# First inner norm of a hybrid encoder layer: three projection units run their first token half on amp*x, and 1/rms and the shift are put in afterwards

## The edit

While the last down products of the first feed-forward block run, ScalarE and VectorE make hi and lo parts of `amp*x` for the first 320 tokens (`ahead_hi`, `ahead_lo`), with the shift as two extra columns. `project_three` takes the place of `project_two`: TensorE runs the first token half of the first three units on these, with the sums of squares (`square_sums`) behind the first unit and the spreading of 1/rms (`spread_rstd`) behind the second; then it runs the last tile, and the second token half of the three units on h as before. When h is done, ScalarE copies the first halves out of PSUM, VectorE multiplies them by 1/rms per token, and ScalarE adds the shift's product. The convolution's history and the bias table come one unit later, on TensorE and on VectorE. `amp` and `gate` of the later norms are made earlier.

```diff
@@ -135,6 +135,7 @@
 SPLIT = 3 * P
 SS_FIRST = (KD - 4) * 5 + 4 * 3
 WHOLE = KD - 4
+AHEAD_W = HALF + 2
 LAST_TURN = 2 * KD - WHOLE - 1
 Y_ACT = WHOLE * P
 Y_SQUARES = SS_FIRST + 2 + 2 * (LAST_TURN - KD)
...
@@ -226,6 +227,7 @@
         ss_tok = keep("ss_tok", [P, 2, NT])
         table_in = keep("table_in", [P, 4])
         w_raw = keep("w_raw", [P, RAW, KD, P])
+        shift_col = keep("shift_col", [P, 4])
 
         def cst(name):
             at, w = CONST_AT[name]
...
@@ -286,6 +288,8 @@
                                   ("b12_hi", [P, KH, HALF], F32R), ("b12_lo", [P, KH, HALF], F32R)])[1:]
         y_out, gain_row, ss_part, r_last = phase([("y_out", [P, NT, D], F32), ("gain_row", [P, D], F32), ("ss_part", [P, NT, KD], F32),
                                                   ("r_last", [P, NT - 3], F32)])
+        (xh_hi, xh_lo) = phase([("ahead_of_xh", [P, 2 * KD * TOK + 2 * HL * KD * P + KH * 7 * HALF - 2 * KD * AHEAD_W], F32),
+                                ("xh_hi", [P, KD, AHEAD_W], F32R), ("xh_lo", [P, KD, AHEAD_W], F32R)])[1:]
         w_hi_half = w_hi[:].rearrange("p a (h k) n -> p (a h) k n", h=2)
         w_lo_half = w_lo[:].rearrange("p a (h k) n -> p (a h) k n", h=2)
         sq_of, std_of, ts_of = (None, sq[:], sq2), (None, std[:], std2), (ts, ts, ts2)
...
@@ -320,6 +324,7 @@
 
             return bank[step % 2][:, 0:n * GROUP]
 
+        xh_hi_done, xh_lo_done, xh_used, XH0 = first_in[0], first_in[1], first_in[2], 32
         raw_sems = [raw_in[0], raw_in[1], x_in_done, c_rows_in]
         RAW1, RAW2 = len(LOADS[0]) // 4, len(LOADS[0]) // 4 + (U_FFN2 - U_IN) // 2
         sums_done, combined, v1_done = turned, placed, act_first
...
@@ -377,6 +382,22 @@
                 at = SEQ
             act.wait_ge(x_done, x_base + m + 1)
             act.activation(sq_of[n][:, m % 2, at:TOK], x_t[:, m, at:TOK], ACT.Square).then_inc(sq_done, 1)
+
+        def ahead_hi(act, n, m):
+
+            act.activation(xh_hi[:, m, 0:HALF], x_t[:, m, 0:HALF], ACT.Copy, scale=amp[:, n, m, 0:1]).then_inc(xh_hi_done, 1)
+
+        def ahead_lo(dve, n, m):
+
+            dve.wait_ge(xh_hi_done, XH0 + m + 2)
+            dve.scalar_tensor_tensor(out=xh_lo[:, m, 0:HALF], in0=x_t[:, m, 0:HALF], scalar=amp[:, n, m, 0:1],
+                                     in1=xh_hi[:, m, 0:HALF].bitcast(F32), op0=ALU.mult, op1=ALU.subtract).then_inc(xh_lo_done, 1)
+
+        def shifts_of(n):
+            return mod[:, 3 * n * KD:3 * n * KD + KD, 0:2]
+
+        def ahead_banks(i):
+            return [pair[i][:, b] for b in range(2)] if i < 2 else [bank[0][:], bank[1][:]]
 
         def act_std(act, n):
 
...
@@ -436,9 +457,18 @@
                 act.wait_ge(hp_done, g + 1)
                 act.wait_ge(hs_done, g + 1)
                 act.activation(h_hi[:, m, at:TOK], h32[:, g % 2, at:TOK], ACT.Copy).then_inc(h_hi_done, 1)
+            act.wait_ge(xh_used, XH0 + 3)
+            for i in range(3):
+                act.activation(shift_col[:, i:i + 1], ahead_banks(i)[0][:, HALF:HALF + 1], ACT.Copy)
+                act.activation(ahead_out(i), ahead_banks(i)[0][:, 0:HALF], ACT.Copy).then_inc(xh_hi_done, 1)
+            for i in range(3):
+                act.wait_ge(xh_lo_done, XH0 + KD + 2 + i)
+                ins = act.activation(ahead_out(i), ahead_out(i), ACT.Identity, bias=shift_col[:, i:i + 1])
+            ins.then_inc(xh_hi_done, 1)
 
         def dve_modulate(dve):
             n = 1
+            ahead_lo(dve, n, KD - 1)
             norm_rstd(dve, n)
 
             def lo(m):
...
@@ -460,6 +490,9 @@
                 if m >= 1:
                     lo(m - 1)
             lo(KD - 1)
+            for i in range(3):
+                dve.wait_ge(xh_hi_done, XH0 + KD + 2 + i)
+                dve.tensor_tensor(ahead_out(i), ahead_out(i), bank[2][:, P:P + HALF], ALU.mult).then_inc(xh_lo_done, 1)
 
         def pool_modulate(pool):
             n = 1
...
@@ -1044,6 +1077,10 @@
                             split_hi(act, U_IN + part - (KD - AHEAD))
                         if not first and part == 1:
                             load_table(act, 3, ACT.Sqrt)
+                        if first and part == 0:
+                            act.wait_ge(tables_done, tables_at(1) + 1)
+                            act.wait_ge(unit_done, DONE0 + end_of["up", NF - 1, "a22"])
+                            act.activation(xh_hi[:, :, HALF:], shifts_of(1), ACT.Copy).then_inc(xh_hi_done, 1)
                         if part >= 1:
                             after(part - 1)
                 if first:
...
@@ -1085,6 +1122,12 @@
                     if kind == "down" and last_up is not None:
                         keep_rows_lo(last_up, (0, 1))
                         last_up = None
+                    if first and kind == "down" and (j, part) == (len(chunks) - 1, 0):
+                        for n_norm in range(1, 3):
+                            dve_amp(dve, n_norm)
+                            dve_gate(dve, n_norm)
+                        dve.wait_ge(xh_hi_done, XH0 + 1)
+                        dve.tensor_tensor(xh_lo[:, :, HALF:], shifts_of(1), xh_hi[:, :, HALF:].bitcast(F32), ALU.subtract).then_inc(xh_lo_done, 1)
                     if kind != "up":
                         split = split_to(split, splits_by(n_, NEAR_LO))
                     if kind == "unit":
...
@@ -1106,6 +1149,8 @@
                             add_first(dve, part, X0 + KD * j + part, DONE0 + end_of[item[:3]])
                         else:
                             add_to_x(dve, n, part, part, X0 + KD * j + part, DONE0 + end_of[item[:3]])
+                        if first and j == len(chunks) - 1 and part:
+                            ahead_lo(dve, 1, part - 1)
                     elif part == "s2":
                         dve.wait_ge(unit_done, done_at(j, "s2"))
                         dve.wait_ge(v1_done, V10 + j - JOB0 + 1)
...
@@ -1347,6 +1392,10 @@
          e_in, e_out, rn, g_end, e_end, m_scale, k_scale, q_var, o_ss, o_std, o_r, mx, l_min, l_sum, l_inv, iw_s, zz, z_abs, a_row, dt_row) = allt[:n_l]
         (x_conv, conv_acc, ik_t, score, relu_s, w_sel, v_f, pick) = allt[n_l:]
         iq_t = aq_t
+
+        def ahead_out(i):
+            return iq_t[:, i, 0:HALF]
+
         sums_t = hist_t[:].rearrange("p m c -> p (m c)")[:, 0:NT * GROUP]
 
         (ik_raw, ik_tb, iq_two) = phase(over_hw + first + [
...
@@ -1579,6 +1628,7 @@
         def mix_pool(pool):
 
             pool.wait_ge(h_lo_done, T_LO + 2 * KD)
+            pool.wait_ge(xh_used, XH0 + 3)
             pool.dma_start(conv_rows[:], a["state_conv"][0].rearrange("b w c -> (b w) c")).then_inc(S["mix_in"], 16)
             pool.dma_start(one_hot[:], a["one_hot"]).then_inc(S["mix_in"], 16)
             pool.dma_start(rel_w[:], a["rel_bias"]).then_inc(S["mix_in"], 16)
...
@@ -1726,6 +1776,12 @@
                         act.wait_ge(S["dots"], N_DOTS)
                         act.wait_ge(S["iqz"], 2)
                     dst = {"iq": iq_t, "gz": gz_t, "aq": aq_t, "ak": ak_t}[kind][:, i] if kind != "ik" else ik_t[:]
+                    if v < 3:
+                        act.wait_ge(xh_hi_done, XH0 + KD + 5)
+                        link(act.activation(dst[:, HALF:], ahead_banks(v)[1][:, 0:HALF], ACT.Copy))
+                        act.sem_inc(S["evac"], 1)
+                        act.sem_inc(pair_free[p], 1)
+                        continue
                     link(act.activation(dst.rearrange("p (a b) -> p a b", a=2), pair[p][:, :, 0:HALF],
                                         ACT.Silu if kind == "gz" else ACT.Copy, scale=AD ** -0.5 if kind == "aq" else 1.0))
                     act.sem_inc(S["evac"], 1)
...
@@ -2166,10 +2222,10 @@
                     if v and IN_UNITS[v - 1][0] == "g":
                         dve.wait_ge(lo_done, u + AHEAD + 2)
                     split_ahead(split_lo, dve, u)
-                if v == 1:
+                if v == 2:
                     conv_history()
                     table_half(0)
-                if v == 2:
+                if v == 3:
                     table_half(1)
                 if (kind, i) == ("tm", 2):
 
...
@@ -2556,8 +2612,8 @@
 
             return (0, 1) if n == 1 else (n,) if 2 <= n < 2 * GH else ()
 
-        def mix_pe(pe, project, project_two, project_mixed):
-            project_two(U_IN, (h_hi, h_lo), h_lo_done, T_LO + KD)
+        def mix_pe(pe, project, project_three, project_mixed):
+            project_three(U_IN)
             pe.wait_ge(rows_in, 8 * 16)
 
             def conv_rows_and_table(part):
...
@@ -2597,12 +2653,13 @@
                 u = U_IN + v
                 if (kind, i) == ("tm", 0):
                     by_tokens(u)
-                elif v >= 2 and kind != "tm":
+                elif v >= 3 and kind != "tm":
                     project(u, 0, (h_hi, h_lo))
-                if v == 2:
+                if v == 3:
+                    pe.wait_ge(S["evac"], 3)
                     for part in range(4):
```

(78 more changed lines are left out.)

## The computation

```python
def trunk_layer(x, c, past, ...):
    mod = jax.nn.silu(c) @ w_mod + b_mod
    sh1, sc1, gt1, sh2, sc2, gt2, sh3, sc3, gt3 = jnp.split(mod, N_MOD, axis=-1)
    x = x + 0.5 * gt1[:, None, :] * swiglu(modulate(rms_norm(x, norm_ffn1), sh1, sc1),
                                            ffn1_w_gate, ffn1_w_up, ffn1_w_down)
    m, new_state = hybrid_mixer(modulate(rms_norm(x, norm_mix), sh2, sc2), past,
                                w_in, w_out, rel_bias, conv_w, a_log, dt_bias, gnorm_w)
    x = x + gt2[:, None, :] * m
    ...

def hybrid_mixer(h, past, w_in, ...):
    ... = jnp.split(h @ w_in, offs, axis=-1)      # aq ak av iq ik iw gq gk gv gz gb ga
```

## Where the time went without the edit

| | us |
|---|---|
| median of 3 runs | 1442.89 (1442.38 to 1443.02) |
| the profiled execution's own time | 1444.95 |
| its span | 1443.2 |
| TensorE busy | 1395.7 (97%) |
| VectorE busy | 895.2 (62%) |
| ScalarE busy | 565.5 (39%) |
| GpSimd busy | 390.9 (27%) |

### One profiled run, no edit

One profiled execution on the slowest core, in us unless ns is written; L12 is line 12 of the kernel. 1 busy time (PEld: TensorE's weight loads), 2 busy tenths in 40 slices (PEclk: granted clock), 3 DMA queues, 4 the chain that ended last, 5 costly groups with the idle time before them and its releaser, 6 DMA issues. The chain is left out here.

```text
span 1443.2 us, 28711 instructions
## 1 busy us (share of the span) xinstructions
PE 1395.7 (97%) x11607; PEld 1311.9 (91%) x11611; DVE 895.2 (62%) x1665; ACT 565.5 (39%) x1127; POOL 390.9 (27%) x353
## 2 busy tenths in 40 slices
PE   5999999999999999999999999898999999999998
PEld 4999999999999989989897667798999999999997
DVE  5546764576477561567967886745567458744864
ACT  5432431342243352554326435524443134413444
POOL 1602421330252251342002221024541234203500
PEclk9999999999999999999999999998999999999999
DMA  9544355445443323322206022241224123331231
GB/s 340 163 132 146 124 166 151 146 150 172 126 139 112 109 62 73 104 61 58 74 22 150 17 80 67 63 130 45 59 59 132 45 59 89 105 101 45 73 103 73
DMA packets 207945, 148.77 MB, mean 103 GB/s; under 512 B 21195, under 2 KB 191468, under 8 KB 207816
## 3 DMA queue, kind: packets, MB, share of 16 engines
q1 hardware_dynamic: 204648, 137.54, 32.1%
q0 software_dynamic: 3168, 9.42, 2.4%
HBM read 139.99 MB, written 6.95 MB: 102 GB/s over the span
## 5 line engine op out<-in xcount | busy, mean ns | idle before, releaser
L1174 PE MATMUL pair<-b_hi,w_hi 128*128 128x320 f32 x720 | 224.3, 311 | 0.0
L1174 PE MATMUL pair<-b_hi,w_lo 128*128 128x320 f32 x720 | 222.5, 309 | 0.0
L1174 PE MATMUL pair<-b_lo,w_hi 128*128 128x320 f32 x720 | 222.4, 309 | 0.0
L1287 PE MATMUL pair<-act_hi,w_hi 128*128 128x320 f32 x656 | 150.8, 311 | 0.0
L1287 PE MATMUL pair<-act_lo,w_hi 128*128 128x320 f32 x656 | 149.5, 309 | 0.0
L1287 PE MATMUL pair<-act_hi,w_lo 128*128 128x320 f32 x656 | 149.4, 309 | 0.0
L559 DVE SCALAR_TENSOR_TENSOR x_t<-pair,gate,x_t 128x320 f32<-128x320 f32 x120 | 52.5, 479 | 155.3 <-PE pair L1287 129.8
L671 ACT ACTIVATE w_hi<-sums_a 128x512 fp32r<-128x512 f32 x72 | 45.1, 626 | 246.6 <-POOL sums_a L705 129.4
L1174 PEld LDWEIGHTS pair<-b_hi,w_hi 128*128 128x128 f32 x720 | 135.1, 188 | 7.0 <-issue 4.5
L1055 DVE TENSOR_TENSOR uvw<-pair,uvw 128x320 f32<-128x320 f32 (+1 forms) x126 | 67.6, 537 | 115.5 <-PE pair L1174 115.4
L1174 PEld LDWEIGHTS pair<-b_lo,w_hi 128*128 128x128 f32 x720 | 135.2, 188 | 0.0
(11 more groups left out here) (499 smaller groups left out, 3219.1 us busy)
## 6 DMA issues: line engine op xcount, KB each, us to landing
w_mod_raw<-w_mod SPq DMA_DIRECT2D x28, 1024.0 KB, 5.9
w_raw<-ffn_w_gate SPq DMA_DIRECT2D x40, 512.0 KB, 3.9
raw_more<-ffn_w_up SPq DMA_DIRECT2D x40, 512.0 KB, 3.8
w_raw<-w_in SPq DMA_DIRECT2D x22, 512.0 KB, 3.8
w_raw<-ffn_w_down SPq DMA_DIRECT2D x16, 384.0 KB, 3.6
raw_more<-ffn_w_down SPq DMA_DIRECT2D x16, 384.0 KB, 3.5
w_mod_a<-w_mod SPq DMA_DIRECT2D x4, 1024.0 KB, 11.7
w_mod_b<-w_mod SPq DMA_DIRECT2D x4, 1024.0 KB, 11.6
```

The costliest lines, as they stand in the source:

```text
L1174: mm = pe.matmul(job_bank(j, BANK_OF[part]), w[:, at, kk], mv[:, kk, s], start=(kk == 0 and v == 0 and part in FIRST_OF_BANK), stop=(kk == ...
L1287: mm = pe.matmul(pair[part % 2][:, b, 0:HALF], w[:, slot, k], mv[:, k, b * HALF:(b + 1) * HALF], start=(k == 0 and v == 0), stop=(k == n - ...
```

## A guess before measuring

The prediction took TensorE to wait on the h chain at the first inner norm, then on late-split weights. Later start +0.3, table copy +1.6 and clock +1.4 sum to +3.3 us; likeliest 1446.0 us, range 1440.5 to 1449.0.

## Timing with the edit

Run time stayed within half a per cent, up by 0.3%.

The changed kernel takes 1447.34 us (median of 8 runs, 1444.81 to 1450.63); the kernel before, run beside it, takes 1442.89 us. The ratio is 1.003 with a 95% interval of 1.0021 to 1.004: slower by 4.45 us. The profiled execution of the changed kernel took 1450.63 us, span 1448.8 us, and is the longest of the eight, so the losses that are read from it add up to more than the difference of the medians.

What follows compares the result with a forecast made beforehand.

Steps and rivals of the forecast that it cites:

- the hole is filled and the three units end 3.4 us earlier: Around the first inner norm: 63 first-half products fill TensorE's idle stretch; three units end at about 535.9, not 539.33.
- 1/rms comes 4.9 us late: At the first inner norm: 42 products and both sums of squares precede its spreading, starting near 516.6 instead of 511.69.
- the fourth unit waits 3.7 us for its weights: At the fourth unit: weights, split only after the h chain, come at 539.6; TensorE idles 3.7 us, starts 0.3 late.
- the token projection loses 1.6 us to the table's copy: Before the token projection: its last split comes behind a table copy that waits for TensorE, 0.4 + 1.2 us.
- The clock, at 1.4 us: Behind TensorE's long idle stretch: the clock may halve again, costing 2.1 us, counted at two in three as 1.4.
- The strongest way to the other side: Late split hidden, clock stays up, the 3.4 us remain: 1439.5 us; faster by over 0.2% was given 0.15.

## Looking back

### Why the prediction was right, and where it was mis-sized

The main cause of the measured outcome: running three units' first halves ahead did shorten the hole at the norm, but ScalarE and VectorE then released the fourth unit and the token projection (the three units done by tokens) too late. TensorE stood for 3.43 us and 1.70 us there, and lost about 1.6 us more behind each at the lower clock. With only the order of ScalarE's and VectorE's programs mended at these two places, the same change took 1439.60 us, 0.9981 (0.9972 to 0.999) of the kernel before, which took 1443.58 us beside it; the change as made is at 1.003.

- **That the hole is filled and the three units end 3.4 us earlier: right.** They ended 29.3 us behind the last down product in the changed kernel's profile, against 31.3 before. What is missing is the clock, which was at its lower level for a stretch behind the sums of squares and cost 1.5 us there. In the profile of the kernel with only the last weights split before the table's copy it stayed up there, and the units ended 27.8 us behind (533.42 - 505.61), 3.5 us earlier than before.
- **That 1/rms comes 4.9 us late, because 42 products and the sums stand before its spreading: right, as a fact, but it is not the loss in itself.** In the execution with the clock up it came 4.8 us later than before (8.47 us behind the down products against 3.69), and 6.3 us in that of the changed kernel. (The prediction put the 42 products at 6.2 us; at the 0.143 us each that it names they are 6.0, and with the clock up they took 6.3.) With both orders mended it was 10.0 us behind in the profiled execution, as late as ever, and the token projection still started 47.79 us behind the down products, against 47.81 before.
- **That the fourth unit waits 3.7 us for its weights, and so starts 0.3 us late: the size was right (3.43 us), the releaser only half.** With the clock up behind the sums of squares TensorE started the unit 31.39 us behind the down products, 0.1 us after the point at which it had left the first three units in the kernel before (31.33), and in the changed kernel's profile 1.6 us after it (32.91). The weights were there at 538.06, near the end of the wait; what came last was ScalarE's copy out of the second unit's bank, which ended at 538.60 because it stood behind the split of the fifth unit's weights. The prediction had not seen that the bank is freed so late. With these weights split early and the banks emptied first the wait was 1.74 us.
- **That the token projection loses 1.6 us to the table's copy: right.** It waited 1.70 us. Moving the table alone, in the kernel before, made the same wait and cost 2.9 us (ratio 1.002, 1.001 to 1.003), the fall of the clock behind it included.
- **The clock, at 1.4 us, was the mis-sized term.** It was put down for the fourth unit alone. The profile of the changed kernel shows 1.6 us lost there, as much again behind the wait at the token projection, and 1.5 us behind the sums of squares, this last only in some executions. So the sum of +0.3 (the fourth unit's later start), + 1.6 (the token projection's wait) and + 1.4 (the clock) = +3.3 us became +1.6 (1.5 of it the clock behind the sums of squares) + 1.7 + 3.2 = +6.5 us in the changed kernel's longest execution. The median difference of 4.45 us is less. That fits executions that do not have every fall, but no run shows how often each comes, so it is not shown that this is why the median lies nearer the forecast than the profile does.
- **The strongest way to the other side, that the late release is hidden, the clock stays up and the 3.4 us remain (1439.5 us), did not come with the change as made.** It came near with the two late releases mended: 1439.60 us, by the ratio 2.7 us less than the kernel before. In the profiled execution of that kernel, its slowest of ten, the clock was up at both places and down behind the sums of squares.

### What to carry to other kernels

When work is moved ahead of a norm to fill a hole, the chain behind it starts later, and everything that the other engines do after that chain starts later with it: look in each engine's program for the next things that the busy engine needs (split weights, an emptied bank), and put those before the chain, or ahead of the copies that nobody waits for. When a step is moved one unit back so that it stays in step, check what stands behind it in the same program; here a copy of 0.48 us that waits for TensorE held up the weights that TensorE wanted next. Price a wait of TensorE with the slower stretch behind it: here a wait of 1.70 us, made alone, cost 2.9 us. And before the difference of two profiles is put down to a change, count from the same instruction in both and look at the clock in the code that the change leaves alone: here 1.1 us of it lay there, beside a fall of the clock.

### What the runs showed of the hardware

TensorE's clock fell behind the 3.43 us wait at the fourth unit in both profiles that have it (granted clock 0.51 and 0.58), and behind the 1.70 us wait in front of the token projection in all three that have that one (0.57, 0.65 and 0.61; a small product over 32 rows stands ahead of it). Behind the 1.74 us wait at the fourth unit, which is left when its weights are split early, it stayed at 1.00 in both profiles. So the length of a wait alone did not say whether the clock would fall.

It also fell without any wait. In the changed kernel the sums of squares, 20 instructions with one column each in 2.2 us, stand between products of the full width. The products behind them ran at the lower level in two profiles (granted clock 0.53 in the changed kernel, 0.56 with both orders mended) and at 1.00 in two (with only the last weights split before the table's copy, and with only the fourth unit's weights split early). The Trainium skill, page "TensorE: Matmul & The Clock Gate", section "What's actually happening", says that how many products run at the lower level differs from run to run of one kernel. The traces agree in that, 16 products in 3.6 us against 24 in 3.3 us for the same instructions.

The clock falls in code that the change leaves alone as well, and not in every execution: between 910 and 925 us of the span it was down in three of the six profiles (0.66 to 0.76 over 5 us) and at 1.00 in the kernel before and in two others. The times of the kernel with both orders mended lie in two groups, six of 1439.0 to 1439.8 us and four of 1442.6 to 1444.6 us, and the mean granted clock is 0.995 to 0.996 in the first and 0.991 to 0.994 in the second. Of these ten executions only the slowest was profiled, so which falls part the two groups is not shown.
